# Which engine makes the low half of which weight piece in a two-piece step

## The chip, the cores and the metric

The kernel runs on the eight cores of one Trainium2 chip. Each core makes 128 of the 1,024 output rows from its own inputs; no data passes between cores. The metric is the device time of one run, which is that of the slowest core. The kernel before was timed in three runs: 337.64, 335.16 and 336.54 us, median 336.54 us.

## What is computed

A hybrid layer: latent tokens `x` (1024 x 1024) and context tokens (256 x 1024) are normalised and modulated, go through one combined projection `w_in`, and then through two mixers, a multi-scale pooling mixer and a 16-head latent attention. Both are gated, projected and merged:

```
h = RMSNorm(x) * (1 + scale) + shift
u, g_pool, q_a, kv_a, g_mla, m_pool, m_mla = split(h @ w_in)
A = pooling mixer(u);  B = latent attention(q_a, kv_a), 16 heads
y = (sigmoid(m_pool) * ((A * SiLU(g_pool)) @ W_pa)
     + sigmoid(m_mla) * ((B * SiLU(g_mla)) @ W_pb)) @ W_out
out = RMSNorm(x + gate * y)
```

## The kernel before, in words

**Weights as pieces.** The weights come from memory in one stream of pieces (`PIECES`), 128 partitions x 2048 float32 each, 1 MB, through a ring of five raw buffers (`wraw`). SyncE issues a transfer when the piece five places ahead in the stream has been used up.

**High and low halves.** Most products are made of three TensorE matmuls on rounded values (`mm3`, lines 261 to 263): high x high, high x low, low x high. So a piece needs a high part (`whi`, ScalarE copies the raw piece into a rounded type, line 735, by `high(p)`) and a low part (`wlo`, raw minus high, line 602, by `low_part`). The low part is made by VectorE as one 128x2048 instruction or by GpSimd as four 128x512 instructions. It can start only when ScalarE has finished the high part of the piece. Which of the two engines makes it is fixed by the set `POOL_LOW`; TensorE, ahead of its first matmul on a piece, waits for the counter of the engine that makes that piece's low part (`wait_lo`).

**Steps.** The main loop has 16 steps, one per attention head. `STEP_UNITS[h]` names the projections that TensorE does in step h beside the head's scores, transposes and values; `step_pieces(h)` gives the split pieces that these need. Steps 0 to 10 and 15 have two pieces, steps 11 to 14 have one. A projection over 1,024 rows (`project`) uses the first piece for its first 12 matmuls and the second for the next 12, into one accumulation. In step 7 and 15 the pieces serve two separate projections (`pm`), one after the other.

**Order on each engine.** Every engine runs a list written out by hand:

- TensorE, step h: transposes of head h-1's weights (line 1442), further transposes, `scores(h)` (lines 1713 to 1717), the last transposes, then the projections of the step; in even steps from 2 on also `values`.
- ScalarE, step h: copies of the transposes, the high part of the **first** piece of step h+1, the last copy, the exponential of head h (line 915), the high part of the **second** piece of step h+1, then the tanh of the step's gate. Step 0 makes both high parts of its own pieces ahead of the exponential. In step 1 the second piece of step 1 and the first of step 2 come ahead of the exponential.
- VectorE, step h: low parts of the transposes, the maximum of head h (line 1260), the evacuations of all projections but the step's last, the gate sum in steps 11 to 14 (`gate_sum`, lines 1337 and 1340), then its low parts of the pieces of step h+1, then the evacuation of the last projection. Step 0 is different: VectorE makes its low part of step 0's own pieces after the maximum of head 0 and after `branch_in(2)` and `branch_in(3)` (line 1205), the last of which waits until TensorE has finished the `u` projections. In step 1 it makes its low parts of the pieces of step 1 and of step 2, after the two `mix` evacuations (line 1307) and before the evacuation of `gp`.
- GpSimd: from step 0 on nothing but its low parts, in the order of the stream.

The pieces of step 0 are `gm` 0 and 1, of step 1 `gp` 0 and 1, of step 2 `gp` 2 and 3, of step 15 `pm` 4 and 5. The three tail pieces (`mm`,3), (`wo`,0), (`wo`,1) are given to GpSimd by name.

Of the kernel before, what the change touches and what calls it, by code (L numbers as in the profile page):

```python
# [121 lines left out]
def unit_pieces(unit):  # L122
    kind, n = unit
    return [(kind, n * UNIT_PIECES[kind] + j) for j in range(UNIT_PIECES[kind])]


def step_pieces(h):

    if h == HEADS:
        return TAIL_PIECES  # L130
    units = STEP_UNITS[h] if h < HEADS else []
    pieces = [p for u in units for p in unit_pieces(u) if p in SPLIT_AT]
    if HALVED in units:
        del pieces[0]
    if h + 1 < HEADS and HALVED in STEP_UNITS[h + 1]:
        pieces.append(unit_pieces(HALVED)[0])
    return pieces
# [2 lines left out]

POOL_LOW = {("qa", 0), ("u", 0), ("u", 1), ("u", 2)}
for _h in range(HEADS):
    POOL_LOW.update(step_pieces(_h)[0::2])
POOL_LOW.update([("mm", 3), ("wo", 0), ("wo", 1)])


# [1852 lines left out]
```

How the kernel before makes its waits and increments, by code:

```python
    def __call__(self, instruction):  # L253
        instruction.then_inc(self.sem, 1)
        self.n += 1
        self.engine.wait_ge(self.sem, self.n)
# [268 lines left out]
        def wait_raw(eng, p):  # L525
            eng.wait_ge(raw_in[AT[p] % NR], 16 * (AT[p] // NR + 1))
# [1 line left out]
        def wait_lo(eng, p):  # L528
            eng.wait_ge(lo_pool if lo_on_pool(p) else lo_dve, LO_COUNT[p])
# [1 line left out]
        def wait_used(eng, p):  # L531
            kind, j = p
            if kind in ("scale", "shift"):
                eng.wait_ge(rows_ps, j + 1 + 4 * (kind == "shift"))
            elif kind == "qn":
                eng.wait_ge(t_ps, T_AT["qn", 2 * j + 1] + 1)
            elif kind == "kb":
                eng.wait_ge(l_ps, L_KR)
            elif p in HALF_AT:
                eng.wait_ge(half_ps, HALF_AT[p] + 1)
            elif kind == "wo":
                eng.wait_ge(r_ps, j - 1)
            else:
                last = {"qr": 1, "mix": 1}.get(kind, j if kind in ("u", "qa", "pm") else j // 2)
                eng.wait_ge(w_ps, W_AT[kind, last] + 1)
# [1 line left out]
        def wait_th(eng, i):  # L548
            if i:
                kind, n = use = TANH[i - 1]
                if kind == "gm":
                    eng.wait_ge(w_free, W_AT[use] + 1)
                elif kind == "mm":
                    eng.wait_ge(th_rdy, i)
                else:
                    eng.wait_ge(zp_rdy if kind == "gp" else mp_rdy, n + 1)
# [5 lines left out]
        def wait_x(eng, t):  # L563
            eng.wait_ge(x_in[t if t < 2 else 1 + t // 2], 16)
```

## Time and profile before

| | before |
|---|---|
| three runs, median (lowest to highest) | 336.54 us (335.16 to 337.64) |
| the profiled execution, device time | 335.26 us |
| span of its slowest core (core 1) | 333.5 us |
| spans of the cores 0 to 7 | 329.6, 333.5, 332.9, 328.6, 329.2, 332.7, 333.1, 329.4 us |
| TensorE matmuls busy | 307.3 us (92%) |
| VectorE, ScalarE, GpSimd busy | 226.1 (68%), 194.5 (58%), 155.5 us (47%) |
| granted TensorE clock, mean of core 1 | 0.993 |

Times inside the execution are in microseconds from the start of core 1's span, unless another core is named. The busy shares are means over stages with different limits; the waits of TensorE inside the 16 steps are few and short, and have their own rows below. A granted clock of 1.00 is 2.4 GHz, 0.50 is 1.2 GHz.

### The profile page before, as it was taken

The page shows a single profiled execution, that of the slowest core. Times are in us where ns is not written, and L with a number is a line of the kernel's source. Part 1 is how long each engine was busy: PE and PEld are TensorE (multiplying, and loading weights), DVE is VectorE, ACT ScalarE, POOL GpSimd, SP SyncE. Part 2 cuts the span into 40 slices and gives each one's busy share as a digit, 9 for nine tenths or more (in the row PEclk, how much of TensorE's full clock was granted, in tenths as well). Part 3 has the DMA queues.
Part 4 walks back from the last instruction along what each step waited for, and adds up shares of the span by engine and source line. Part 5 has one row for each costly group of instructions (what it writes and reads, how often), then busy time and mean ns, then how long its engine had stood idle before and what let it go on. Part 6 is the DMA issues. An engine that isn't in the chain of part 4 may idle for free.

```text
span 333.5 us, 5088 instructions; the slowest of 8 cores (328.6 to 333.5 us)
## 1 busy us (share of the span) xinstructions
PE 307.3 (92%) x1980; PEld 266.1 (80%) x1980; DVE 226.1 (68%) x320; ACT 194.5 (58%) x265; POOL 155.5 (47%) x129
## 2 busy tenths in 40 slices
PE   8799999786998898999999999999999979899991
PEld 8667899686877887898898898898897869687781
DVE  1755798799485737845735567555459589778985
ACT  3735766852848666457646755646463654765443
POOL 2100990348575667336326506614632498087700
PEclk9999999997999999999999999999999999999999
DMA  7999999916578499961961773574553869773911
GB/s 119 315 374 321 332 305 336 322 35 232 157 257 284 143 256 294 290 202 78 255 236 59 241 241 105 205 237 160 204 172 101 284 224 230 268 243 141 295 81 63
DMA packets 11896, 72.51 MB, mean 217 GB/s; under 512 B 1600, under 2 KB 1856, under 8 KB 3808
## 3 DMA queue, kind: packets, MB, share of 16 engines
q1 hardware_dynamic: 11872, 72.18, 67.6%
q8 instruction: 16, 0.26, 0.3%
q14 instruction: 8, 0.07, 0.1%
HBM read 71.65 MB, written 0.52 MB: 216 GB/s over the span
## 4 chain that ended last, share of the span: by engine, by line
PE 64%; DVE 16%; ACT 7%; issue 5%; DMA 4%; POOL 3%; SPq 0%; DVEq 0%; ACTq 0%
PE psW L261 8%; PE psW L263 7%; PE psW L262 7%; PE psT L1442 6%; PE psW L1518 3%; POOL wlo L602 3%; DVE wlo L602 3%; ACT whi L735 3%; PE psT L1660 3%; DMA wraw<-in_stream 2%; PE psS L1716 2%; DMA xa<-in_xk 2%; PE psS L1715 2%; PE psS L1714 2%; PE psS L1717 2%
## 5 line engine op out<-in xcount | busy, mean ns | idle before, releaser
L602 POOL TENSOR_TENSOR wlo<-wraw,whi 128x512 fp32r<-128x512 f32 x88 | 122.4, 1423 | 122.8 <-ACT whi L735 122.8
L735 ACT ACTIVATE whi<-wraw 128x2048 fp32r<-128x2048 f32 x41 | 78.2, 1915 | 10.6 <-DMA wraw<-in_stream 8.0
L602 DVE TENSOR_TENSOR wlo<-wraw,whi 128x2048 fp32r<-128x2048 f32 (+1 forms) x20 | 49.5, 2479 | 23.3 <-ACT whi L735 23.3
L1019 DVE TENSOR_TENSOR ptL<-psT,ptH 128x512 fp32r<-128x512 f32 (+1 forms) x48 | 27.2, 594 | 21.3 <-ACT ptH L735 21.3
L261 PE MATMUL psW<-whi,hTH 128*128 128x512 f32 (+1 forms) x88 | 35.0, 398 | 4.5 <-POOL wlo L602 3.4
L735 ACT ACTIVATE ptH<-psT 128x512 fp32r<-128x512 f32 (+1 forms) x48 | 23.5, 526 | 20.4 <-PE psT L1442 20.4
L263 PE MATMUL psW<-whi,hTL 128*128 128x512 f32 (+1 forms) x88 | 33.6, 381 | 0.0
L262 PE MATMUL psW<-wlo,hTH 128*128 128x512 f32 (+1 forms) x88 | 33.5, 380 | 0.0
L1260 DVE TENSOR_REDUCE nmax<-psS 128x1 f32<-128x1280 f32 x16 | 23.8, 1489 | 12.8 <-PE psS L1717 12.7
L915 ACT ACTIVATE E<-psS,nmax 128x1280 f32<-128x1280 f32 x16 | 21.3, 1333 | 11.7 <-DVE nmax L1260 11.7
L1442 PE MATMUL psT<-ident,E 128*128 128x128 f32 x160 | 22.7, 273 | 1.6 <-DVE ptL L1019 1.6
L261 PEld LDWEIGHTS psW<-whi,hTH 128*128 128x128 f32 x88 | 16.6, 188 | 8.3 <-issue 2.6
L263 PE MATMUL psO<-ptH,ctokL 128*128 128x256 f32 x80 | 22.6, 283 | 0.0
L262 PE MATMUL psO<-ptL,ctokH 128*128 128x256 f32 x80 | 22.6, 283 | 0.0
L261 PE MATMUL psO<-ptH,ctokH 128*128 128x256 f32 x80 | 22.6, 283 | 0.0
L1442 PEld LDWEIGHTS psT<-ident,E 128*128 128x128 f32 x160 | 18.5, 140 | 3.3 <-issue 2.0
L1518 PE MATMUL psW<-wx,xTH 128*128 128x384 f32 x64 | 19.6, 369 | 0.0
L263 PEld LDWEIGHTS psW<-whi,hTL 128*128 128x128 f32 x88 | 16.5, 188 | 3.3
L262 PEld LDWEIGHTS psW<-wlo,hTH 128*128 128x128 f32 x88 | 16.6, 189 | 2.7
L1713 PE MATMUL psS<-cTH,qtH 128*128 128x512 f32 (+1 forms) x48 | 18.3, 382 | 0.0
L685 POOL TENSOR_SCALAR gtH<-ws,gain 128x256 fp32r<-128x256 f32 x8 | 7.2, 925 | 21.6 <-DVE wx L1019 21.6
L1716 PE MATMUL psS<-k2H,q2T 128*128 128x512 f32 (+1 forms) x48 | 17.1, 357 | 0.0
(231 smaller groups left out, 758.6 us busy)
## 6 DMA issues: line engine op xcount, KB each, us to landing
wraw<-in_stream SPq DMA_DIRECT2D x58, 1024.0 KB, 7.5
xs<-in_xk SPq DMA_DIRECT2D x4, 1024.0 KB, 26.5
row<-in_rows SPq DMA_DIRECT2D x6, 256.0 KB, 8.5
xa<-in_xk SPq DMA_DIRECT2D x2, 512.0 KB, 11.6
wv<-in_wv SPq DMA_DIRECT2D x1, 1024.0 KB, 11.0
wkv<-in_wkv SPq DMA_DIRECT2D x1, 768.0 KB, 14.8
gate<-in_gate_b SPq DMA_DIRECT2D x1, 512.0 KB, 11.5
xo<-in_xk SPq DMA_DIRECT2D x1, 512.0 KB, 8.0
```

Source lines behind the costliest of these rows:

```text
L261: nc.tensor.matmul(out, ah, bh, start=first, stop=False)
L262: nc.tensor.matmul(out, ah, bl, start=False, stop=False)
L263: return nc.tensor.matmul(out, al, bh, start=False, stop=last)
L602: last = engine.tensor_tensor(lo(p)[:, cols], raw(p)[:, cols], hi(p)[:, cols].bitcast(F32), ALU.subtract)
L735: return nc.scalar.activation(out, x, ACT.Copy, scale=scale)
L915: nc.scalar.activation(E[:], psS[:, 0:KEYS], ACT.Exp, bias=nmax[:, h:h + 1], accum_out=sums[:, h:h + 1]).then_inc(e_rdy, 1)
L1019: return tt(out, x, h.bitcast(F32), ALU.subtract)
L1260: nc.vector.tensor_reduce(nmax[:, h:h + 1], psS[:, 0:KEYS], AX_X, ALU.max, negate=True).then_inc(nmax_rdy, 1)
L1442: return nc.tensor.transpose(out, x, ident[:])
L1518: mm(ps[:, 0:2 * KVW], xTH[:, b, f], w[:, kt].rearrange("p a n -> p (a n)"), start=(kt == 0), stop=False)
L1713: mm(out, qtH[:, h, :], cTH[:, c], start=True, stop=False)
L1716: mm(out, q2T[:, h, :], k2H[:, c], start=False, stop=False)
```

## The change

In the steps with two pieces, the set of pieces whose low part GpSimd makes now holds the second piece instead of the first; VectorE gets the first. Steps with one piece keep it on GpSimd, and so do the pieces named on the last line.

```diff
 POOL_LOW = {("qa", 0), ("u", 0), ("u", 1), ("u", 2)}
 for _h in range(HEADS):
-    POOL_LOW.update(step_pieces(_h)[0::2])
+    POOL_LOW.update(step_pieces(_h)[1::2] or step_pieces(_h))
 POOL_LOW.update([("mm", 3), ("wo", 0), ("wo", 1)])
```

The counts on which TensorE waits (`LO_COUNT`) follow from the set. ScalarE's, TensorE's and SyncE's lists stay as they are; VectorE's and GpSimd's low parts stand at the same places of their lists.

## Rows read from the trace of the kernel before

**Rows 1.** The page, part 4: chain that ended last, share by engine.
```profile
PE 64%; DVE 16%; ACT 7%; issue 5%; DMA 4%; POOL 3%; SPq 0%; DVEq 0%; ACTq 0%
```

**Rows 2.** Timeline, TensorE: start, duration, instruction, [idle before, releaser].
```profile
114.91 0.47 PE L261 MATMUL psW<-whi,hTH 128*128 128x512 f32 x1 [1.15 <-POOL wlo L602]
...
120.47 1.03 PE L1442 MATMUL psT<-ident,E 128*128 128x128 f32 x8
...
133.22 0.50 PE L261 MATMUL psW<-whi,hTH 128*128 128x512 f32 x1 [1.07 <-DVE wlo L602]
...
136.08 1.04 PE L1442 MATMUL psT<-ident,E 128*128 128x128 f32 x8
...
160.93 0.63 PE L1442 MATMUL psW<-ident,pooled 128*128 128x128 f32 x4 [0.42 <-DVE sg L1310]
...
233.77 0.48 PE L261 MATMUL psW<-whi,hTH 128*128 128x512 f32 x1
```

**Rows 3.** Timeline, GpSimd, in steps 0, 1 and 3.
```profile
109.43 5.33 POOL L602 TENSOR_TENSOR wlo<-wraw,whi 128x512 fp32r<-128x512 f32 x4 [4.53 <-ACT whi L735]
...
130.98 3.34 POOL L602 TENSOR_TENSOR wlo<-wraw,whi 128x512 fp32r<-128x512 f32 x1
...
152.73 5.03 POOL L602 TENSOR_TENSOR wlo<-wraw,whi 128x512 fp32r<-128x512 f32 x4 [7.89 <-ACT whi L735]
```

**Rows 4.** Timeline, ScalarE: high parts of second pieces.
```profile
109.26 1.90 ACT L735 ACTIVATE whi<-wraw 128x2048 fp32r<-128x2048 f32 x1
...
129.54 1.93 ACT L735 ACTIVATE whi<-wraw 128x2048 fp32r<-128x2048 f32 x1 [0.78 <-DMA wraw<-in_stream]
...
226.74 1.91 ACT L735 ACTIVATE whi<-wraw 128x2048 fp32r<-128x2048 f32 x1
```

**Rows 5.** Timeline, VectorE, in steps 0, 1 and 3.
```profile
114.20 2.71 DVE L602 TENSOR_TENSOR wlo<-wraw,whi 128x2048 fp32r<-128x2048 f32 x1
...
129.45 0.69 DVE L1307 TENSOR_TENSOR pooled<-psW,row 128x512 f32<-128x512 f32 x1 [0.95 <-PE psW L1811]
130.06 3.11 DVE L602 TENSOR_TENSOR wlo<-wraw,whi 128x2048 fp32r<-128x2048 f32 x1
...
157.89 2.29 DVE L602 TENSOR_TENSOR wlo<-wraw,whi 128x2048 fp32r<-128x2048 f32 x1 [2.25 <-ACT whi L735]
```

**Rows 6.** Timeline, VectorE and TensorE, steps 12 to 15.
```profile
257.05 2.59 DVE L1340 SCALAR_TENSOR_TENSOR gacc<-wraw,cond,gacc 128x1024 f32<-128x1024 f32 x2
...
277.00 4.09 DVE L1340 SCALAR_TENSOR_TENSOR gacc<-wraw,cond,gacc 128x1024 f32<-128x1024 f32 x2
281.01 3.37 DVE L602 TENSOR_TENSOR wlo<-wraw,whi 128x2048 fp32r<-128x2048 f32 x1
...
287.37 0.41 PE L1442 MATMUL psT<-ident,E 128*128 128x128 f32 x2 [1.16 <-DVE ptL L1019]
...
288.57 0.47 PE L261 MATMUL psW<-whi,zTH 128*128 128x512 f32 x1 [0.34 <-DVE zTL L1019]
```

**Rows 7.** Timeline, TensorE: core 1; then step 13, core 5 (two rows), core 6 (two).
```profile
67.18 0.41 PE L1518 MATMUL psW<-wc,xTH 128*128 128x384 f32 x1 [2.29 <-issue]
...
266.51 0.59 PE L261 MATMUL psW<-whi,hTH 128*128 128x512 f32 x1 [2.06 <-POOL wlo L602]
...
270.92 1.03 PE L1442 MATMUL psT<-ident,E 128*128 128x128 f32 x8
...
268.08 0.47 PE L261 MATMUL psW<-whi,hTH 128*128 128x512 f32 x1 [1.62 <-POOL wlo L602]
...
270.90 1.04 PE L1442 MATMUL psT<-ident,E 128*128 128x128 f32 x8
```

**Rows 8.** Windows: length, PE busy (x), PEclk, DMA share, GB/s; cores 0, 1, 5.
```profile
68.00:70.00 2.00, 2.00 (x9) 0.50 0.15 61
...
68.00:70.00 2.00, 2.00 (x15) 1.00 0.01 4
...
267.00:269.00 2.00, 2.00 (x6) 0.50 0.94 373
```

## The prediction

> **What bounds the kernel now.** I read the chain of waits first. It lies on TensorE for 64%, on VectorE for 16%, on GpSimd for 3% [rows 1]; so what counts is where TensorE stands still. In TensorE's timeline through the 16 steps there are few such places, and those that a low part or VectorE's queue causes are in [rows 2] and [rows 6]: 1.15 us ahead of step 0's `gm` (for GpSimd's low part), 1.07 us in the middle of step 1's `gp` (for VectorE's), 0.42 us in step 3, and 1.16 and 0.34 us in step 15. From 136 to 250 us TensorE otherwise runs without a gap. Then I read the other engines at those places: when each high part is done on ScalarE [rows 4], when VectorE's place in its list comes [rows 5], and how long a low part takes alone and beside the other engine [rows 3, 5].
>
> **How long a low part takes.** VectorE needs 2.29 us alone, GpSimd 5.03 us for its four parts, 1.26 us each [rows 3, 5]. Beside each other they don't share, they take turns by instruction. VectorE's at 130.06 took 3.11 us, and GpSimd's that was issued at 130.98 took 3.34 us: it came to an end 1.26 us after VectorE was done. VectorE had waited for the GpSimd instruction in front (to 130.98), then ran its 2.2 us. The Trainium skill says this in "SBUF — State Buffer", section "SBUF: two separate sides": VectorE with two SBUF inputs and GpSimd lock a shared port pair, and the loser stands still for a whole instruction. The trace agrees, and by two engines that shared evenly the term for step 0 below would be 1.5 us.
>
> **Step 0: a loss of 2.3 us.** The high parts of `gm` 0 and 1 are ready at 109.3 and 111.16 [rows 4]. Before, GpSimd made `gm` 0 from 109.43 to 114.76 [rows 3], and TensorE, free since 113.76, began at 114.91. VectorE comes to its low part only at 114.20, behind `branch_in(3)`, which waits for TensorE's last `u` matmul [rows 5]. That place doesn't move, and now the piece needed first waits there. GpSimd makes `gm` 1 meanwhile, from 111.2; its third part ends at 111.2 + 3 x 1.26 = 115.0, so VectorE waits 0.8 us for it and runs 2.15 us, to 117.15. TensorE begins at 117.25: 2.3 us late, after 3.5 us of standing still. Bounds from the same rows: 1.7 if VectorE meets no GpSimd instruction (114.20 + 2.29), 3.0 if it meets one at its start. `gm` 1 is done at 118.4, and is wanted 2.8 us after the start, at 120.1: no wait.
>
> **Step 1: a loss of 2.0 us more.** All of VectorE's and TensorE's work moves by 2.3. VectorE's low parts stand behind the second `mix` evacuation, which TensorE's `mix` matmuls release at 129.45 [rows 5], now 131.8. Before, `gp` 0 had long been made by GpSimd, TensorE ran the first 12 matmuls at once, and stood 1.07 us for `gp` 1, to 133.22; the transposes behind the projection follow at 136.08 [rows 2]. Now VectorE makes `gp` 0 at 132.4. GpSimd, with `gp` 1, started at 126.4 and is through at 131.5; its next (`gp` 3) waits for the high part, in ScalarE's list behind the exponential, so 133.0 at the earliest (131.47 before [rows 4]). So VectorE runs alone, to 134.7; TensorE begins at 134.8 and needs 5.56 us for 24 matmuls (114.91 to 120.47 [rows 2]): the transposes follow at 140.4 instead of 136.1, which is 4.3, of it 2.0 new. TensorE stands still for 3.0 us ahead of it. Bounds: 1.7, if `gp` 0 takes the bare 2.15 us and follows the evacuation at once, to 3.2, if GpSimd gets in ahead of it with one 1.26 us part. `gp` 2, on VectorE behind it, is wanted at 144.3 and done by 138.
>
> **The clock: a loss of 3.0 us.** Two waits of TensorE of 3.0 to 3.5 us are new in kind. All eight cores have one of 2.3 us at 65 to 67 us (core 1's is in [rows 7]). Behind it the granted clock is 0.50 (1.2 GHz) on cores 0, 3, 4, 6 and 7, 0.68 on core 5, and 1.00 (2.4 GHz) on cores 1 and 2 (two of the eight are in [rows 8]). In step 13 the slower cores wait about 2 us; core 5 then ran at 0.50, and its 12 matmuls took 4.41 us where core 6 needed 2.82 [rows 7, 8]: a fall costs 1.59 us. So after 2 to 2.3 us the clock fell in 7 of 12 cases, and after 1.0 to 1.2 us in steps 0 and 1 never. Waits of 3.0 and 3.5 us are longer than any of these; I take a fall in each, at 1.5 (part of the slow stretch can lie in the wait itself), bounds 0 and 1.6 each. This is read off, not proved: it is the least sure term.
>
> **Steps 2 to 10: nothing, or 0.2 gained.** The price of the exchange here is that GpSimd begins only behind the second high part. The tightest step is 10: high part done at 228.65 [rows 4], GpSimd to 233.7; TensorE begins the projection at 233.77 [rows 2] and wants the second piece 2.7 later, at 236.5. 2.8 us are left, so nothing is late; elsewhere as much or more. VectorE makes the first piece earlier, and its wait for the second high part (2.25 us at 157.89 [rows 5]) goes. It was not on TensorE's path except in step 3, where `gm`'s evacuation stood 0.2 us behind it; the 0.42 us wait [rows 2] becomes about 0.2. The steps with one piece do not change, nor does any DMA order.
>
> **Steps 14 and 15: a gain of 1.5 us.** In step 14 VectorE does two gate sums and its low part, then evacuates `mm`; tanh, copies and TensorE's waits of 1.16 and 0.34 us hang on that. The gate sums take 4.09 us for two, because GpSimd is making `pm` 4 then; alone they took 2.59 us. The low part takes 3.37 instead of 2.29 us [rows 5, 6]. Now GpSimd's piece is `pm` 5, whose high part comes only at 280.0, so the gate sums run alone and VectorE's low part (its high part was made ahead of the exponential) ends near 281.8 instead of 284.38. 2.6 us earlier is more than the 1.5 us that TensorE waits, so 1.5 is gained, with what TensorE does next on its own path; bounds 0 and 2. `pm` 5, ready near 286.5, is wanted near 290.
>
> **Sum.** 2.3 + 2.0 + 3.0 - 0.2 - 1.5 = 5.6 us. On the profiled execution, whose 335.26 us are 1.76 above its span, this is 340.9; it lies 1.28 below the median of the three runs, so on 336.54 I forecast **342.1 us**. The delay lasts, as the 114 us behind step 1 are TensorE's own.
>
> **Rivals.** (1) *The clock holds.* The two long waits pass as the 2.3 us wait does on cores 1 and 2, and the sum is 5.6 - 3.0 = 2.6: 339.1 us. For it: core 1, the slowest, kept its clock behind 2.3 us. Against it: five of eight did not, and here are four slow cores with two waits each; the slowest of them counts. (2) *The delay is given back at the stream*, and the kernel is not slower. Step 13's `mm` 0 is late by about 2 us (2.06 [rows 7]), behind a transfer; if that transfer kept its time when TensorE is late, this wait would swallow 2.1 of the 5.6. With the clock falling in one of the two places the sum is 2.0, 338.5 us; with it falling in neither 0.5, 337.0. It decides if the stream there runs by its own pace. Against it: the transfer goes into a buffer that VectorE's gate sum frees, which is behind TensorE's work and moves along. (3) *GpSimd's second pieces come late* in the middle steps. If the 2.8 us were used up by 1 us in each of the five tight short steps, 5 us more: 347.1. Against it: nothing with two SBUF inputs is in VectorE's list just there. (4) That the change doesn't do what it says is no case: twelve steps have two pieces, and no other set or order is touched.
>
> **How the numbers follow.** Forecast with at least most of the clock's loss 0.66; (1) 0.20; (2) 0.08; (3) 0.04; 0.02 for a gain that I don't see. A measurement of this kernel can tell 1% (3.4 us) from no change. Faster by over 1% (below 333.2): 0.02. Slower by over 1% (above 339.9): most of the forecast's case, a little of (1), and (3): 0.70. Within 1%, the rest of (1) and (2): 0.28. The range has the losses of steps 0 and 1 at 3.4 to 6.2, the clock at 0 to 3.2, the gains at 0.2 to 2.2, and 1 us of scatter between runs: from 338.2, which holds most of (1), to 345.0 us.
>
> **What would show it.** In the changed kernel's trace: TensorE's first `gm` matmul near 117.3, released by VectorE, with a wait of 3.5 us; the first `gp` matmul near 134.8 (or 136.3 with one fall ahead of it), wait 3.0; no wait in the middle of `gp`; a granted clock of 0.50 behind either wait on the slow cores; in step 14 gate sums of 2.6 us for two, and the 1.16 us wait gone. I am wrong if VectorE's low part of step 0 comes ahead of 114.2, if the clock stays at 1.00, or if TensorE waits on `POOL wlo` in a middle step.

## The result, and the profile after

| | before | changed |
|---|---|---|
| median of all runs | 335.87 us (4 runs, 335.16 to 337.64) | 341.06 us (4 runs, 340.90 to 375.78) |
| profiled execution, device time | 335.26 us | 341.16 us |
| span of its slowest core | 333.5 us (core 1) | 339.3 us (core 2) |
| spans of the cores 0 to 7 | see the table of the kernel before | 334.0, 337.3, 339.3, 334.4, 336.5, 334.2, 337.1, 332.9 us |

The change made the kernel slower by 5.2 us in the medians: the ratio is 1.0157, with a 95% interval of 1.0114 to 1.0200. The forecast was 342.1 us, 5.6 more than its own base. The run of 375.78 us was in a slow state, with the cores of one die at granted clocks of 0.80 to 0.87; such runs are left out of every ratio in this document, but not of the medians and the lowest and highest times.

The page of the changed kernel (columns of a group: line, engine, operation, tiles and shapes, count, busy us, mean ns of one, idle time before and its releaser):

```profile
PE 314.0 (93%) x1980; PEld 272.0 (80%) x1980; DVE 222.8 (66%) x320; ACT 194.7 (57%) x265; POOL 159.5 (47%) x129
...
PEclk9999999996999979599999999999999999999999
...
PE 69%; DVE 14%; ACT 6%; DMA 4%; issue 4%; POOL 1%; SPq 0%; DVEq 0%; ACTq 0%
...
L602 DVE TENSOR_TENSOR wlo<-wraw,whi 128x2048 fp32r<-128x2048 f32 (+1 forms) x20 | 47.7, 2390 | 4.1 <-ACT whi L735 4.1
L261 PE MATMUL psW<-whi,hTH 128*128 128x512 f32 (+1 forms) x88 | 36.8, 418 | 7.4 <-DVE wlo L602 6.6
```

Read alone, the page looks like an improvement. VectorE is busy for 3.3 us less, and the share of VectorE and GpSimd in the chain fell against [rows 1]. What costs is in two other places: the last row, where TensorE's first matmuls on a piece now stand idle for 6.6 us behind VectorE's low parts, and the clock line. Each of its digits is 8.5 us; the 7 and the 5 are the two slices from 119 to 127 us and from 136 to 144 us. TensorE is busy for 6.7 us more with the same work. Of that, 4.4 us are the slow matmuls of these two slices, as worked out below. Another 2.0 us lie in the first 40 us (37.7 us busy on this core, 35.8 on core 1 of before, both at a granted clock of 1.00), ahead of anything that the change touches; so does the 6 of the tenth slice.

The waits of TensorE on core 2 (total us, times, longest):

```profile
PE psW L261 <- DVE wlo L602: 6.6, 2, 3.5
...
PE psW L261 <- POOL wlo L602: 0.8, 1, 0.8
```

Two waits for VectorE's low parts, and a single one for GpSimd's in the whole kernel. TensorE's timeline on core 2 says where (start, duration, instruction, [idle before, releaser]):

```profile
118.04 0.47 PE L261 MATMUL psW<-whi,hTH 128*128 128x512 f32 x1 [3.53 <-DVE wlo L602]
...
121.37 0.63 PE L262 MATMUL psW<-wlo,hTH 128*128 128x512 f32 x1
121.79 0.63 PE L263 MATMUL psW<-whi,hTL 128*128 128x512 f32 x1
...
124.08 0.39 PE L262 MATMUL psW<-wlo,hTH 128*128 128x512 f32 x1
124.31 0.40 PE L263 MATMUL psW<-whi,hTL 128*128 128x512 f32 x1
...
125.23 1.03 PE L1442 MATMUL psT<-ident,E 128*128 128x128 f32 x8
...
137.24 0.77 PE L261 MATMUL psW<-whi,hTH 128*128 128x512 f32 x1 [3.07 <-DVE wlo L602]
...
145.58 1.04 PE L1442 MATMUL psT<-ident,E 128*128 128x128 f32 x8
...
170.34 0.63 PE L1442 MATMUL psW<-ident,pooled 128*128 128x128 f32 x4 [0.33 <-DVE sg L1310]
...
276.31 0.47 PE L261 MATMUL psW<-whi,hTH 128*128 128x512 f32 x1 [0.82 <-POOL wlo L602]
```

Step 0's `gm` begins behind a wait of 3.53 us where it was 1.15 [rows 2]; step 1's `gp` behind one of 3.07 us, where a wait of 1.07 us stood in its middle. Behind the first wait the matmuls follow each other every 0.42 us (121.37 to 121.79), and a little later every 0.23 us (124.08 to 124.31). So the 24 matmuls of `gm` take 7.19 us, from 118.04 to 125.23, instead of 5.56 [rows 2], and those of `gp` 8.34 us. The granted clock in windows (length, busy us and instructions of each engine, PEclk, DMA share, GB/s) goes with that:

```profile
118.00:120.00 2.00, 1.96 (x7) 1.67 (x8) 0.00 (x0) 1.65 (x1) 1.04 (x1) 0.83 0.94 307
120.00:122.00 2.00, 2.00 (x6) 1.52 (x5) 0.00 (x0) 0.00 (x0) 0.00 (x0) 0.50 0.20 82
...
138.00:140.00 2.00, 2.00 (x7) 1.52 (x6) 2.00 (x1) 0.00 (x0) 2.00 (x2) 0.50 0.81 340
140.00:142.00 2.00, 2.00 (x6) 1.59 (x5) 0.37 (x1) 0.00 (x0) 2.00 (x2) 0.50 0.00 0
142.00:144.00 2.00, 2.00 (x8) 1.56 (x7) 0.00 (x0) 0.00 (x0) 1.97 (x2) 0.70 0.00 0
```

Both falls are there: from 1.00 (2.4 GHz) to 0.50 (1.2 GHz). VectorE's and GpSimd's timelines on core 2 show why the low parts are late, and what is gained at the end:

```profile
114.54 0.48 DVE L1205 TENSOR_SCALAR pooled<-psW,cinv 128x256 f32<-128x256 f32 x1 [2.13 <-PE psW L263]
114.94 2.95 DVE L602 TENSOR_TENSOR wlo<-wraw,whi 128x2048 fp32r<-128x2048 f32 x1
...
134.21 0.69 DVE L1307 TENSOR_TENSOR pooled<-psW,row 128x512 f32<-128x512 f32 x1 [1.03 <-PE psW L1811]
134.81 5.56 DVE L602 TENSOR_TENSOR wlo<-wraw,whi 128x2048 fp32r<-128x2048 f32 x2
...
284.84 2.60 DVE L1340 SCALAR_TENSOR_TENSOR gacc<-wraw,cond,gacc 128x1024 f32<-128x1024 f32 x2
...
287.36 2.29 DVE L602 TENSOR_TENSOR wlo<-wraw,whi 128x2048 fp32r<-128x2048 f32 x1
```

```profile
111.98 7.06 POOL L602 TENSOR_TENSOR wlo<-wraw,whi 128x512 fp32r<-128x512 f32 x4 [6.31 <-ACT whi L735]
```

In step 0 VectorE stands 2.13 us idle for TensorE's last `u` matmul (the evacuation at 114.54), and only behind that comes the low part for which TensorE then waits. It takes 2.95 us where alone it takes 2.29 [rows 5], and GpSimd's four, beside it, 7.06 where alone they take 5.03 [rows 3]: the engines stand still for each other. The Trainium skill ("SBUF — State Buffer", section "SBUF: two separate sides") has the port pair that VectorE and GpSimd share locked for a whole instruction. The trace agrees: GpSimd's third instruction would end near 111.98 + 3 x 1.26 = 115.8, 0.8 us behind VectorE's start, and the 2.1 us that are left of the 2.95 are near the 2.29 of a low part alone. In step 14 the two gate sums take 2.60 us instead of 4.09 and the low part 2.29 instead of 3.37 [rows 6]. TensorE's two waits of step 15, 1.16 and 0.34 us [rows 6], are gone with that; the same two instructions on core 2 of the changed kernel:

```profile
293.93 0.38 PE L1442 MATMUL psT<-ident,E 128*128 128x128 f32 x2
...
294.51 0.48 PE L261 MATMUL psW<-whi,zTH 128*128 128x512 f32 x1
```

**Where the 5.8 us of span went.** From the end of `u` to the transposes behind `gp`, core 1 of before took 22.32 us (113.76 to 136.08); core 2 of the changed kernel took 31.07 (114.51 to 145.58), 8.75 more. Of that 2.4 is the longer first wait, 2.0 the second (3.07 less 1.07), 1.6 the first slow stretch (7.19 less 5.56), and 2.8 the second (8.34 less 5.56). From there to the first `pm` 4 matmul of step 15 before took 152.49 us (136.08 to 288.57), the changed kernel 148.93 (to 294.51), 3.6 less: 1.5 from the two waits of step 15, 0.1 from step 3, 1.5 from a shorter wait in step 13 (0.82 where core 1 had 2.29; its row stands under rival (2) below), and 0.5 in small pieces. The rest is 0.75 us by which TensorE was later already at the end of `u`, ahead of the change, and 0.1 less behind `pm` 4.

### The profile page after: what moved, and what is told of

Read it like the earlier page. It is cut to its first block, busy times and chain, and to the rows that moved or that the text cites. A ratio compares the mean times of both kernels' runs of the same rounds, so it can differ in the third digit from the quotient of the medians.

```text
span 339.3 us, 5088 instructions; the slowest of 8 cores (332.9 to 339.3 us)
## 1 busy us (share of the span) xinstructions
PE 314.0 (93%) x1980; PEld 272.0 (80%) x1980; DVE 222.8 (66%) x320; ACT 194.7 (57%) x265; POOL 159.5 (47%) x129
## 4 chain that ended last, share of the span: by engine, by line
PE 69%; DVE 14%; ACT 6%; DMA 4%; issue 4%; POOL 1%; SPq 0%; DVEq 0%; ACTq 0%
PE psW L261 9%; PE psW L263 9%; PE psW L262 9%; PE psT L1442 7%; PE psW L1518 3%; PE psS L1716 2%; PE psS L1715 2%; PE psS L1714 2%; PE psS L1713 2%; PE psS L1717 2%; PE psO L263 2%; PE psO L262 2%; PE psO L261 2%; DVE wlo L602 2%; DMA xa<-in_xk 2%
## 5 line engine op out<-in xcount | busy, mean ns | idle before, releaser
L602 POOL TENSOR_TENSOR wlo<-wraw,whi 128x512 fp32r<-128x512 f32 x88 | 126.4, 1467 | 125.6 <-ACT whi L735 125.6
L602 DVE TENSOR_TENSOR wlo<-wraw,whi 128x2048 fp32r<-128x2048 f32 (+1 forms) x20 | 47.7, 2390 | 4.1 <-ACT whi L735 4.1
L261 PE MATMUL psW<-whi,hTH 128*128 128x512 f32 (+1 forms) x88 | 36.8, 418 | 7.4 <-DVE wlo L602 6.6
L263 PE MATMUL psW<-whi,hTL 128*128 128x512 f32 (+1 forms) x88 | 35.2, 400 | 0.0
L262 PE MATMUL psW<-wlo,hTH 128*128 128x512 f32 (+1 forms) x88 | 35.1, 399 | 0.0
L261 PEld LDWEIGHTS psW<-whi,hTH 128*128 128x128 f32 x88 | 17.6, 200 | 11.5 <-issue 8.3
L263 PEld LDWEIGHTS psW<-whi,hTL 128*128 128x128 f32 x88 | 17.6, 200 | 3.7
L262 PEld LDWEIGHTS psW<-wlo,hTH 128*128 128x128 f32 x88 | 17.7, 202 | 3.1
L1714 PE MATMUL psS<-cTL,qtH 128*128 128x512 f32 (+1 forms) x48 | 17.1, 356 | 0.0
```

Of the source, the lines that this page charges most:

```text
L261: nc.tensor.matmul(out, ah, bh, start=first, stop=False)
L262: nc.tensor.matmul(out, ah, bl, start=False, stop=False)
L263: return nc.tensor.matmul(out, al, bh, start=False, stop=last)
L602: last = engine.tensor_tensor(lo(p)[:, cols], raw(p)[:, cols], hi(p)[:, cols].bitcast(F32), ALU.subtract)
L1714: mm(out, qtH[:, h, :], cTL[:, c], start=False, stop=False)
```

## The experiments

Ratios are against runs of the kernel before on the same chip, with their 95% interval; "this" and "before" are medians in us. I asked three things: whether each step costs what the prediction says, whether the clock costs something besides the waits, and whether it is the exchange or the place in VectorE's list that loses the time. Experiments 1 to 3 and the first run of experiment 5 were made on a chip on which the kernel before takes 341.21 us.

**1 to 3. One step at a time.** Each has the exchange in some steps only:

```diff
-    POOL_LOW.update(step_pieces(_h)[1::2] or step_pieces(_h))
+    POOL_LOW.update((step_pieces(_h)[1::2] or step_pieces(_h)) if _h == 0 else step_pieces(_h)[0::2])
```

(`_h == 1` and `_h >= 2` in the other two.)

> The kernel before with the exchange in step 0 alone. My theory: 2.3 us for VectorE's late gm 0 and about 1.5 us for the clock behind a 3.5 us wait, nothing back: +3.8, 339.7 us. Rival: the clock does not fall: +2.3, 338.2. Rival that the delay is given back at step 13's wait for a transfer: +0 to +1.7.

> The kernel before with the exchange in step 1 alone. My theory: 2.0 us for gp 0 behind the mix evacuation and about 1.5 us for the clock behind a 3 us wait: +3.5, 339.4 us. With GpSimd on gp 1 only until about 129, VectorE meets no GpSimd instruction. Rival: the clock holds: +2.0, 337.9. Rival: nothing, as the second half of gp had to wait anyway: +0.9 or less.

> The kernel before with the exchange in steps 2 to 10 and 15, not in 0 and 1. My theory: these steps lose nothing and give 0.1 to 0.2 us in step 3 and 1.5 us in steps 14 and 15: -1.6, 334.3 us, a ratio near 0.995. Rival: GpSimd's second pieces come late somewhere in the middle: no gain, or slower than 335.9. Rival: the 1.5 us is taken back behind step 15, in the tail: -0.2.

| | this | before | ratio |
|---|---|---|---|
| step 0 only | 345.25 | 341.21 | 1.0117 (1.0051 to 1.0183) |
| step 1 only | 344.29 | 341.21 | 1.0099 (1.0064 to 1.0135) |
| steps 2 to 15 | 338.99 | 341.21 | 0.9947 (0.9914 to 0.9980) |

That is +4.0, +3.1 and -2.2 us by the medians, 4.9 together, for a change of +5.2; +3.8, +3.5 and -1.6 were expected. Each step has its own cost, and the sum agrees with the whole, within intervals that leave it about 3 us of play. TensorE's timeline and a window of "step 0 only", core 1:

```profile
117.45 0.77 PE L261 MATMUL psW<-whi,hTH 128*128 128x512 f32 x1 [3.52 <-DVE wlo L602]
...
137.16 0.55 PE L261 MATMUL psW<-whi,hTH 128*128 128x512 f32 x1 [0.53 <-DVE wlo L602]
```

```profile
118.00:120.00 2.00, 2.00 (x6) 1.60 (x5) 0.00 (x0) 0.71 (x1) 1.66 (x2) 0.50 0.54 225
```

and the timeline and a window of "step 1 only", core 1:

```profile
113.27 0.52 PE L261 MATMUL psW<-whi,hTH 128*128 128x512 f32 x1 [1.11 <-POOL wlo L602]
...
131.89 0.53 PE L261 MATMUL psW<-whi,hTH 128*128 128x512 f32 x1 [3.30 <-DVE wlo L602]
...
139.09 1.04 PE L1442 MATMUL psT<-ident,E 128*128 128x128 f32 x8
```

```profile
132.00:134.00 2.00, 2.00 (x6) 1.57 (x7) 2.00 (x1) 0.00 (x0) 2.00 (x2) 0.54 0.41 168
```

With step 0 alone the wait ahead of `gm` is 3.52 us and the clock falls behind it, while `gp` keeps its wait in the middle. With step 1 alone it is the other way round: 1.11 us ahead of `gm`, and 3.30 ahead of `gp`, whose matmuls then take 7.20 us (131.89 to 139.09). Neither long wait needs the other.

**4. The gain at the end alone** (`_h == 15` in the same line):

> The kernel before with the exchange of step 15's two pieces alone (their low parts are made in step 14). My theory: the whole gain of steps_2_on (0.9947) is there: -1.5 us, a ratio of 0.9955; the two gate sums of step 14 take 2.6 instead of 4.1 us and the low part 2.3 instead of 3.4. Rival: the gain is spread over the middle steps, where VectorE no longer waits for the second high part, and step 15 alone gives nothing: 1.000.

Measured: 333.92 against 335.74, ratio 0.9947 (0.9916 to 0.9978), -1.8 us. VectorE's timeline on core 0:

```profile
272.31 2.60 DVE L1340 SCALAR_TENSOR_TENSOR gacc<-wraw,cond,gacc 128x1024 f32<-128x1024 f32 x2
...
274.82 2.28 DVE L602 TENSOR_TENSOR wlo<-wraw,whi 128x2048 fp32r<-128x2048 f32 x1
```

Step 15's pair alone gives the same ratio as all of steps 2 to 15, so the exchange in steps 2 to 10 is worth nothing that these runs can measure, with intervals of about 1 us to either side. The rows show the mechanism: without GpSimd beside them the gate sums and the low part take 4.8 us together, where it was 7.4 [rows 6].

**5. Filling the waits.** If the clock's fall costs something of its own, TensorE must be kept busy in the two waits, with no wait shortened. In the changed kernel TensorE multiplies constants, into a buffer that is free then, ahead of `gm` and `gp`; this adds work that the reference doesn't have and leaves none out.

```diff
+FILL = {("gm", 0): 28, ("gp", 0): 24}
...
+            def fill(n):
+                for _ in range(n):
+                    mm(psO[:, 0:P], ones[:].to_broadcast([P, P]), ones[:].to_broadcast([P, P]), start=True, stop=True)
...
                 for use in further_uses(h):
+                    if use in FILL:
+                        fill(FILL[use])
                     work(use)
```

> The changed kernel with matmuls on constants, whose result nobody reads, put into TensorE's two long waits: 28 (about 3.0 us) ahead of step 0's gm, 24 (about 2.6 us) ahead of step 1's gp. They end before the low part is there, so the waits for it stay as they are in sum, but TensorE is not idle in them. My theory: the clock fell behind both waits because TensorE stood still, so it stays at 1.00 here and the kernel is about 2.5 to 3 us faster than the changed one, 338.2 us, or 2.3 to 2.7 above the kernel before (335.9). Rival: the falls are the chip's own, or the two late low parts are the whole 5 us: then no gain, 341.1.

Measured: 347.75 against 341.21, ratio 1.0199 (1.0133 to 1.0266). The expectation of 338.2 us (2.3 to 2.7 above the kernel before) missed, by the size of the filler, here in TensorE's timeline on core 1:

```profile
114.06 6.41 PE L1792 MATMUL psO<-ones 128*128 128x128 f32 x56
```

Each filler is recorded as two instructions of 0.114 us, so 28 of them last 6.4 us and overrun a wait of 3.5 us by nearly 3, and the same again in step 1. This run decides nothing. With 14 and 12 fillers instead, beside the changed kernel unaltered on the same chip:

> The changed kernel as it is, to have it on the same chip as the runs beside it. All theories: a ratio of 1.013 to 1.020 to the kernel before, as 5.2 us of 335.9 were measured first.

> The changed kernel with matmuls on constants in TensorE's two long waits, this time 14 and 12. In filled_waits 28 of them took 6.41 us (two recorded instructions each) and so outlasted the wait of 3.5 us by about 3, and 24 outlasted the one of 3.1 us by as much. 14 take about 3.2 us and 12 about 2.8, less than the waits. My theory: the clock stays up behind both, and it is 2.5 to 3 us faster than changed_again. Rival: the clock is not TensorE's doing, and it is as slow as changed_again.

| | this | before | ratio |
|---|---|---|---|
| changed kernel | 340.78 | 335.76 | 1.0150 (1.0108 to 1.0191) |
| with 14 and 12 fillers | 338.48 | 335.76 | 1.0088 (1.0058 to 1.0118) |

TensorE's timeline with the fillers, core 6, the slowest, and two of its windows:

```profile
115.44 3.28 PE L1792 MATMUL psO<-ones 128*128 128x128 f32 x28
...
119.12 0.47 PE L263 MATMUL psW<-whi,hTH 128*128 128x512 f32 x1 [0.39 <-DVE wlo L604]
...
124.68 1.03 PE L1444 MATMUL psT<-ident,E 128*128 128x128 f32 x8
...
136.70 0.47 PE L263 MATMUL psW<-whi,hTH 128*128 128x512 f32 x1 [0.40 <-DVE wlo L604]
...
142.25 1.04 PE L1444 MATMUL psT<-ident,E 128*128 128x128 f32 x8
```

```profile
120.00:122.00 2.00, 2.00 (x11) 1.62 (x10) 0.00 (x0) 0.23 (x1) 0.12 (x1) 1.00 0.22 90
...
138.00:140.00 2.00, 2.00 (x11) 1.65 (x10) 1.85 (x1) 0.00 (x0) 2.00 (x1) 1.00 0.00 0
```

The low parts are as late as in the changed kernel: the filler of 3.28 us and the 0.39 us behind it are the same wait. But the clock stays at 1.00, `gm` takes 5.56 us (119.12 to 124.68) and `gp` 5.55; on all eight cores both take 5.5 to 5.6. The kernel is 2.3 us faster in the medians with this useless work than without it (the means are 2.4 apart; by the scatter of the 4 and 10 runs that is good to about 1.5 us, so the gain is clear of noise but its size is rough). That is what the two falls cost in the medians, and the 2.7 us that stay against before are the waits less the gain at the end.

The changed kernel beside it was profiled too. On its slowest core, core 7, both falls are of the usual size:

```profile
118.19 0.77 PE L261 MATMUL psW<-whi,hTH 128*128 128x512 f32 x1 [3.52 <-DVE wlo L602]
...
125.24 1.04 PE L1442 MATMUL psT<-ident,E 128*128 128x128 f32 x8
...
137.24 0.47 PE L261 MATMUL psW<-whi,hTH 128*128 128x512 f32 x1 [3.08 <-DVE wlo L602]
...
144.39 1.04 PE L1442 MATMUL psT<-ident,E 128*128 128x128 f32 x8
```

`gm` takes 7.05 us and `gp` 7.15, which is 3.1 us more than 5.56 twice.

**6. Another place in VectorE's list.** If the place loses the time and not the exchange, the exchange can stay: VectorE makes `gm` 0 as soon as its high part is there, ahead of `branch_in(2)` and `branch_in(3)`, and `gp` 0 in step 0, ahead of the evacuations of step 1. The maximum of head 0 moves too, behind `gm` 0 and `branch_in(2)`.

```diff
-            maximum(0)
+            low(("gm", 0))
             branch_in(2)
+            maximum(0)
             branch_in(3)
-            for p in step_pieces(0):
-                low(p)
+            low(("gp", 0))
...
-                for p in step_pieces(1)[:2] + step_pieces(2)[:2] if h == 1 else step_pieces(h + 1)[:2] if h else []:
+                for p in step_pieces(2)[:2] if h == 1 else step_pieces(h + 1)[:2] if h else []:
```

> The changed kernel with VectorE's list altered at two places: in step 0 the low part of gm 0 comes ahead of the evacuation of u 2 and the maximum, not behind the evacuation of u 3; the low part of gp 0 comes directly behind, in step 0, not behind step 1's mix evacuations. My theory: the place in VectorE's list is the whole loss. gm 0 is then ready near 112.1, before TensorE is done with u 3 (113.8), gp 0 near 121, so neither wait is there, nor the kernel before's of 1.15 and 1.07 us, nor a fall of the clock: -1.15 - 1.07 - 1.7 = -3.9 us against the kernel before, a ratio of 0.988. Rival: the later maximum of head 0 delays the exponential and with it step 1, or GpSimd's gm 1 and gp 1 come late: ratio 0.995 or above.

Measured: 332.16 against 335.76, ratio 0.9896 (0.9839 to 0.9953). It was run twice more. The first repetition left a single run for the comparison (331.54 us of seven), which gives no interval. The second:

> The kernel of early_lows once more against the kernel before, for a narrower interval. My theory: a ratio of 0.988 to 0.991, 332 us. Rival: 0.995, the gain of steps_2_on alone, 334 us.

Measured: 332.59 against 335.05, ratio 0.9928 (0.9904 to 0.9953), from 12 runs. That lies between the 0.988 to 0.991 of the theory and the 0.995 of the rival. This version beats the kernel before by 2.5 to 3.6 us, and the changed one, which ran beside it in the first run, by 8.6. Against the kernel before it also holds step 15's gain of about 1.8 us (experiment 4), so what steps 0 and 1 give by themselves is 0.7 to 1.8 us, near the noise; that the loss of the changed kernel is gone is far outside it. VectorE's timeline in the first run, core 0, the slowest:

```profile
108.49 4.49 DVE L602 TENSOR_TENSOR wlo<-wraw,whi 128x2048 fp32r<-128x2048 f32 x2 [3.38 <-ACT whi L735]
...
119.75 2.29 DVE L602 TENSOR_TENSOR wlo<-wraw,whi 128x2048 fp32r<-128x2048 f32 x1 [4.55 <-ACT whi L735]
```

and TensorE's:

```profile
117.93 0.50 PE L261 MATMUL psW<-whi,hTH 128*128 128x512 f32 x1 [0.51 <-POOL wlo L602]
```

`gm` 0 is the second of the pair at 108.49, done by 113.0, before TensorE ends `u`; `gp` 0 is done by 122.0, ahead of TensorE's use. Of the waits in question (1.15 and 1.07 us before, 3.5 and 3.1 after) only 0.5 us is left on every core, in the middle of `gm`, for GpSimd's second piece.

## Why the prediction was right, point by point

- **Step 0: right.** It said a low part that starts at 114.2, meets GpSimd for 0.8 us, and makes TensorE wait 3.5 us. The wait was 3.52 to 3.54 us on all eight cores, and the low part took 2.93 to 2.95 us. The term was 2.3 and 2.4 was measured. One remark beside it is wrong: 1.5 us is not what even sharing gives, but what follows if the two engines don't slow each other at all (114.20 + 2.15). With each at half its pace while both are busy, the low part would take over 4 us, by my estimate from 2.29 and 5.03 us alone [rows 3, 5]; the 2.95 us fit the taking of turns and neither of these two. Also, GpSimd's instruction of [rows 3] ends 1.15 us behind VectorE's of [rows 5], not 1.26; nothing hangs on that.
- **Step 1: right.** A wait of 3.0 us was forecast and 3.07 or 3.08 measured on all eight cores, with VectorE's low part directly behind the second `mix` evacuation, and no wait in the middle of `gp`.
- **The clock: right in kind, its sizes off.** The forecast took a fall at each wait, 1.5 us each. Behind the first wait it fell on all eight cores, and cost 1.4 to 1.6 us on seven of them, 2.9 on core 6. Behind the second it fell on five cores (0, 1, 2, 5, 6), at a cost of 1.3 to 2.8, and not on three. On core 2, the slowest, the second cost 2.8 us: above the bound of 1.6, which I had read from a shorter slow stretch [rows 7, 8]. The step that was mis-sized is this term: 4.4 us on core 2 in the profiled execution, 3.1 on the slowest core of the changed kernel's second profiled execution, 2.3 us in the medians of experiment 5, for the 3.0 forecast. Of the twelve cases from which the forecast read the clock, two were waits of 1.6 us (cores 2 and 6 in step 13) and not of about 2; neither of these fell.
- **Steps 2 to 10: right.** 0.2 was forecast, 0.1 is in the trace (0.42 to 0.33 us), and none of these steps waits for GpSimd on any core. That disposes of rival (3).
- **Steps 14 and 15: right.** Both waits are gone and the gate sums take 2.60 us; 1.5 was forecast, experiment 4 gives 1.8 (0.7 to 2.8).
- **Rival (1), the clock holds:** false on every core at the first wait. Experiment 5 made it true by force, and then the kernel stood 2.7 us above before, where the rival had said 2.6.
- **Rival (2), the stream gives it back:** not in the size that it needs, but its step was too quickly set aside. I had said that step 13's transfer moves along with TensorE's work. On core 2 the wait was 0.82 us; before, it was 2.29 on core 1 and 1.58 on core 2 (TensorE's timeline of the kernel before, core 1, then core 2):

```profile
268.44 0.47 PE L261 MATMUL psW<-whi,hTH 128*128 128x512 f32 x1 [2.29 <-POOL wlo L602]
...
267.88 0.47 PE L261 MATMUL psW<-whi,hTH 128*128 128x512 f32 x1 [1.58 <-POOL wlo L602]
```

  Three cores (1, 2 and 6) have this wait before and after. TensorE came to it 6.2 to 9.2 us later in the changed kernel, and the wait shrank by only 0.4 to 0.8. Had the transfer kept its time, it would be zero on all three; so the rival's condition is false, and what I had said holds for the larger part. Which cores wait here, and how long, also differs between two executions of the changed kernel (core 1: 1.90 us in one, none in the other). Whether the delay or chance makes the rest stays open.
- **The sum: its closeness is in part luck.** On core 2 the clock's term was 1.4 us above the forecast, and against core 1 of before the wait in step 13 was 1.5 us shorter, which stood in no term. The two cancel.

## What to carry to other kernels

When two engines exchange work, first ask where in its own list the new owner comes to it, and behind whose wait: the same exchange cost 5 us with the two low parts behind evacuations that wait for TensorE, and gained 2.5 to 3.6 with them ahead of these; about 1.8 us of gain from step 15 is in both numbers. A long wait of TensorE ahead of dense matmuls can cost more than itself: behind the waits of 3.1 to 3.5 us here (two on each of eight cores) the clock fell in 13 of 16 cases, and took another 1.3 to 2.9 us. Two engines that block each other by whole instructions are worth separating where one of them is on the path, as step 14 shows.

## What was not expected of the hardware

- The slow stretch behind a wait of 3.1 to 3.5 us has no fixed length: the loss was 1.3 to 1.6 us at most places, but 2.8 on core 2 at step 1 and 2.9 on core 6 at step 0, behind waits of the same length. In "step 0 only" it was 2.6 to 2.9 on four of the eight cores (0, 4, 6, 7). What decides this, the runs don't show.
- On one chip the granted clock had a third value in long stretches, as in this window of "step 0 only", core 1, ahead of the second wait, and the kernel before took 341.21 us there instead of 335 to 336:

```profile
134.00:136.00 2.00, 2.00 (x10) 1.65 (x9) 2.00 (x2) 1.84 (x1) 0.95 (x1) 0.81 0.40 143
```

- A matmul of these float32 constants, 128x128, is two recorded instructions of 0.114 us (56 for 28 in 6.41 us). Counting matmuls in the program gives half of the time.
